# Column order of the modulated activations, and the order of work in the output-projection loop of a hybrid attention and MoE block

## The edit

1. xs gets another column order: column k * 128 + j of xs is column j * 8 + k of h2. The product that writes xs reads x2 with a stride of 8 elements and writes contiguous elements; the scale and shift rows are brought into the same order once. The transposes in `mix` and in `experts` then read 128 neighbouring columns instead of every eighth.
2. On ScalarE, in a step of `mix`, the copy of xT and the mixers' root move from before (the copy) and between (the root) to behind the Square and the root of x2.
3. On VectorE, the mean and the reciprocal of the next tile's mixers move from ahead of x2's to behind the product.

```diff
--- before.py
+++ after.py
@@ -1279,6 +1279,14 @@
         x_rows = T["x"].rearrange("b s d -> (b s) d")
         scale_in, shift_in, gain_in = xs[:, 1], x2[:, 1], term[:]
 
+        def by_chunk(ap):
+
+            return ap.rearrange("p (j k) -> p k j", k=KD)
+
+        def chunks(ap):
+
+            return ap.rearrange("p (k j) -> p k j", k=KD)
+
         def tiles(eng, step):
 
             step(0, 0)
@@ -1364,7 +1372,7 @@
                 pe.wait_ge(xs_ready, t + 1)
                 pe.wait_ge(x_copied, t)
                 for k in range(KD):
-                    ins = pe.transpose(turn[:, k // 4, (k % 4) * P:(k % 4 + 1) * P], xs[:, b, k::KD],
+                    ins = pe.transpose(turn[:, k // 4, (k % 4) * P:(k % 4 + 1) * P], xs[:, b, k * P:(k + 1) * P],
                                        ident)
                 ins.then_inc(x_turned, 1)
 
@@ -1448,8 +1456,6 @@
                                         g1row[:], ALU.mult, ALU.mult).then_inc(conv_gated, 1)
                 ve.wait_ge(conv_gated, t + 1)
                 ve.tensor_tensor(x2[:, b], x2[:, b], term[:], ALU.add).then_inc(x2_ready, 1)
-                if not (isinstance(t, int) and t == NT - 1):
-                    mixers_scale(t + 1, 1 - b)
                 ve.wait_ge(x2_squared, t + 1)
                 ve.tensor_scalar(xstat[:, b, 1:2], xstat[:, b, 0:1], 1 / D, EPS, ALU.mult, ALU.add
                                  ).then_inc(x2_step, 1)
@@ -1457,7 +1463,7 @@
                 ve.reciprocal(xstat[:, b, 1:2], xstat[:, b, 1:2]).then_inc(x2_step, 1)
                 ve.wait_ge(x2_scale, t + 1)
                 ve.wait_ge(st_xs[b], uses(t, b))
-                ve.scalar_tensor_tensor(xs[:, b], x2[:, b], xstat[:, b, 2:3], scrow[:],
+                ve.scalar_tensor_tensor(chunks(xs[:, b]), by_chunk(x2[:, b]), xstat[:, b, 2:3], chunks(scrow[:]),
                                         ALU.mult, ALU.mult).then_inc(x_scaled, 1)
 
             def logit(t, b):
@@ -1479,6 +1485,8 @@
                 if not isinstance(t, int) or t >= 2:
                     logit(t - 2, b)
                 add_conv(t, b)
+                if not last:
+                    mixers_scale(t + 1, 1 - b)
 
             def modulation():
                 spread = turn.rearrange("p a n -> p (a n)")
@@ -1486,9 +1494,9 @@
                 ve.wait_ge(mod_summed, 2)
                 ve.tensor_tensor(scale_in, scale_in, spread, ALU.add).then_inc(mod_read, 1)
                 ve.wait_ge(mod_read, 2)
-                ve.scalar_tensor_tensor(scrow[:], scale_in, 1.0, gain_in, ALU.add, ALU.mult)
+                ve.scalar_tensor_tensor(chunks(scrow[:]), by_chunk(scale_in), 1.0, by_chunk(gain_in), ALU.add, ALU.mult)
                 ve.wait_ge(mod_summed, 3)
-                ve.tensor_tensor(shrow[:], shift_in, spread, ALU.add).then_inc(mod_read, 1)
+                ve.tensor_tensor(chunks(shrow[:]), by_chunk(shift_in), by_chunk(spread), ALU.add).then_inc(mod_read, 1)
                 ve.wait_ge(mod_read, 3)
                 ve.wait_ge(ld_r, 16 * 4)
 
@@ -1536,16 +1544,16 @@
                 last = isinstance(t, int) and t == NT - 1
                 if not last:
                     mixers_in(t + 1, 1 - b)
-                if not isinstance(t, int) or t >= 1:
-                    copy_x(t - 1, 1 - b)
                 if not last:
                     act.wait_ge(m_reduced, t + 2)
                 act.wait_ge(x2_ready, t + 1)
                 act.activation(junk, x2[:, b], ACT.Square, accum_out=xstat[:, b, 0:1]).then_inc(x2_squared, 1)
+                act.wait_ge(x2_step, t * 2 + 2)
+                act.activation(xstat[:, b, 2:3], xstat[:, b, 1:2], ACT.Sqrt).then_inc(x2_scale, 1)
                 if not last:
                     mixers_scale(t + 1, 1 - b)
-                act.wait_ge(x2_step, t * 2 + 2)
-                act.activation(xstat[:, b, 2:3], xstat[:, b, 1:2], ACT.Sqrt).then_inc(x2_scale, 1)
+                if not isinstance(t, int) or t >= 1:
+                    copy_x(t - 1, 1 - b)
 
             mixers_in(0, 0)
             for k in range(2 * NCH):
@@ -1863,7 +1871,7 @@
                     pe.wait_ge(turn_act if g % 2 else turn_dve, r * (PAIRS * 3) + q * 3 + (1 + g // 2))
                     for j in range(2):
                         k = 2 * g + j
-                        at = slice(k, None, KD)
+                        at = slice(k * P, (k + 1) * P)
                         pe.transpose(turn[:, g % 2, 2 * j * P:(2 * j + 1) * P], xa[:, 0, at], ident)
                         ins = pe.transpose(turn[:, g % 2, (2 * j + 1) * P:(2 * j + 2) * P], xb[:, at], ident)
                     ins.then_inc(turned, 1)
@@ -1875,7 +1883,7 @@
                     pe.wait_ge(turn_act if g else turn_dve, r * (PAIRS * 3) + q * 3 + 3)
                     for j in range(4):
                         k = 4 * g + j
-                        ins = pe.transpose(turn[:, g, j * P:(j + 1) * P], xa[:, 1, k::KD], ident)
+                        ins = pe.transpose(turn[:, g, j * P:(j + 1) * P], xa[:, 1, k * P:(k + 1) * P], ident)
                     ins.then_inc(turned, 1)
 
             def gate_up(q, b, r):
```

## What the kernel has to compute

```python
def rms_norm(x, g):
    xf = x.astype(jnp.float32)
    y = xf * lax.rsqrt(jnp.mean(xf * xf, axis=-1, keepdims=True) + RMS_EPS)
    return (y * g.astype(jnp.float32)).astype(x.dtype)

def modulate(h, shift, scale):
    return h * (1.0 + scale[:, None, :]) + shift[:, None, :]
...
# reference(), from the mixers on: attn and conv are (1, 2048, 512) each
mixed = jnp.concatenate([rms_norm(attn, attn_out_g[l]), rms_norm(conv, conv_out_g[l])], axis=-1)
x = x + g1[:, None, :] * (mixed @ w_out[l])
h2 = modulate(rms_norm(x, norm2_g[l]), sh2, sc2)
x = x + g2[:, None, :] * hier_moe(h2, w_router_group[l], b_router_group[l], w_router_expert[l],
                                  b_router_expert[l], w_exp_gate[l], w_exp_up[l], w_exp_down[l])
...
# hier_moe: router logits of h2, the best group, the best two experts in it, then per expert
g_logits = (hf @ w_rg + b_rg).astype(jnp.float32)
e_logits = (hf @ w_re + b_re).astype(jnp.float32).reshape(T, N_GROUPS, EXPERTS_PER_GROUP)
...
xb = h_pad[tok]
a = jax.nn.silu(xb @ w_gate[e]) * (xb @ w_up[e])
return a @ w_down[e]
```

## Where the time went without the edit

| | |
|---|---|
| median of 3 runs | 1963.08 us (1960.35 to 1963.08) |
| profiled execution | 1963.08 us, span 1961.3 us |
| mean granted TensorE clock | 0.949 |
| busy: PE, DVE, ACT, POOL | 1765.6, 1218.6, 861.2, 885.3 us |
| `mix`, tile loop | about 1110 to 1320 us |
| `experts` | about 1360 to 1890 us |

### One profiled run, no edit

The page is one execution under the profiler, slowest core; times in us unless marked ns, Lnnn a source line. Parts: engine busy times, 40 slices in busy tenths (PEclk is TensorE's granted clock), DMA queues, the critical chain, the costliest instruction groups (busy, mean ns, idle before and its releaser), DMA issues. The chain is left out here.

```text
span 1961.3 us, 26589 instructions
## 1 busy us (share of the span) xinstructions
PE 1765.6 (90%) x8819; PEld 1464.3 (75%) x8820; DVE 1218.6 (62%) x1999; ACT 861.2 (44%) x1472; POOL 885.3 (45%) x903
## 2 busy tenths in 40 slices
PE   2999999996999999999995999983999999999970
PEld 2677878773777777777784788872999999999960
DVE  4697989867666666666652766656355555555544
ACT  3535454315677677676675332320222222222214
POOL 0032323112788788788795233323234343434320
PEclk8999999996999999999998999986999999999995
DMA  7656565540000000000003544324699999999948
GB/s 287 200 151 188 164 192 151 145 117 2 4 9 9 9 7 9 9 7 9 9 9 110 212 139 160 139 97 161 235 286 288 288 293 288 292 283 291 288 90 342
DMA packets 159264, 292.62 MB, mean 149 GB/s; under 512 B 24421, under 2 KB 106560, under 8 KB 150730
## 3 DMA queue, kind: packets, MB, share of 16 engines
q1 hardware_dynamic: 136586, 222.18, 32.5%
q0 software_dynamic: 20224, 69.22, 14.0%
q10 hardware_dynamic: 2368, 0.17, 0.1%
HBM read 230.71 MB, written 60.82 MB: 149 GB/s over the span
## 5 line engine op out<-in xcount | busy, mean ns | idle before, releaser
L1212 POOL TENSOR_TENSOR plo<-KR,phi 128x512 fp32r<-128x512 f32 (+1 forms) x320 | 353.1, 1123 | 44.7 <-ACT KR L1171 44.5
L1020 DVE TENSOR_REDUCE cmax<-tbank 128x1 f32<-128x512 f32 (+2 forms) x320 | 193.4, 605 | 107.0 <-PE tbank L835 101.8
L1170 ACT ACTIVATE phi<-tbank 128x512 fp32r<-128x512 f32 (+1 forms) x320 | 170.9, 534 | 142.6 <-PE tbank L884 138.1
L387 PE MATMUL pbank<-hhi,wslhi 128*128 128x512 f32 x512 | 206.8, 404 | 6.8 <-DVE wsllo L440 6.8
L387 PE MATMUL pbank<-hlo,wslhi 128*128 128x512 f32 x512 | 201.3, 393 | 0.0
L387 PE MATMUL pbank<-hhi,wsllo 128*128 128x512 f32 x512 | 201.2, 393 | 0.0
L331 POOL DMA_DIRECT2D wmod<-in_w_ada x64 | 48.4, 757 | 305.5 <-DVE macc L519 295.2
L1890 PE MATMUL ebank<-xTe,wg 128*128 128x192 f32 x1024 | 173.4, 328 | 1.8 <-DVE aT L1980 0.9
L1890 PEld LDWEIGHTS ebank<-xTe,wg 128*128 128x128 f32 x1024 | 169.5, 191 | 4.8 <-issue 1.3
L1890 PE MATMUL ebank<-xTe,wu 128*128 128x192 f32 x1024 | 171.6, 326 | 0.0
L1171 ACT ACTIVATE KR<-tbank 128x512 f32<-128x512 f32 (+1 forms) x320 | 169.2, 529 | 0.0
(11 more groups left out here) (286 smaller groups left out, 3814.1 us busy)
## 6 DMA issues: line engine op xcount, KB each, us to landing
wg<-in_w_exp_gate SPq DMA_DIRECT2D x32, 1024.0 KB, 6.5
wu<-in_w_exp_up SPq DMA_DIRECT2D x32, 1024.0 KB, 9.4
wd<-in_w_exp_down SPq DMA_DIRECT2D x32, 1024.0 KB, 5.4
wraw<-in_w_in SPq DMA_DIRECT2D x60, 512.0 KB, 4.1
wmod<-in_w_ada POOLq DMA_DIRECT2D x64, 256.0 KB, 3.4
xt<-in_x SPq DMA_DIRECT2D x4, 2048.0 KB, 10.4
wada<-in_w_ada SPq DMA_DIRECT2D x4, 2048.0 KB, 18.8
mixed<-mix_dram SPq DMA_DIRECT2D x16, 512.0 KB, 4.4
```

The source lines that it names most:

```text
L387: ins = pe.matmul(out, w[:, S % 3, k], h[:, n % 2, k], start=k == 0 and j == 0, stop=k == KD - 1 and j == 2)
L1020: W(ve.tensor_reduce(cmax[:, i % 2, n:n + 1], plain[:, chunk % 2, 0:w], AX.X, ALU.max), plain_read)
L1170: A(act.activation(step_of(phi, m), scores[:, m % 2, j * P:512], ACT.Exp), phi_done)
L1212: po.tensor_tensor(step_of(plo, m), step_of(probs, m), step_of(phi, m).bitcast(F32), ALU.subtract).then_inc(plo_done, 1)
```

## Measured

Change in run time: +2.5%.

| | before | after |
|---|---|---|
| median | 1962.01 us (1960.35 to 1963.08, 4 runs) | 2009.61 us (2009.22 to 2013.87, 4 runs) |
| ratio | | 1.0248, 95% interval 1.023 to 1.0266 |
| span of the profiled execution | 1961.3 us | 2008.9 us |
| mean granted TensorE clock | 0.949 | 0.939 |
| end of `mix` (the first cast of `route` starts) | 1323.54 us | 1371.35 us |

The account below looks back on a forecast made before the run. The prediction took TensorE, busy for all of the 14.02 us of a tile, as the bound, so only its waits count. It summed 1963 + 14 + 9 + 1 = 1987 us, 8 times in 10 between 1974 and 1997.

Parts of the forecast that it names:

- the new order gains nothing and costs about 1 us of waiting per tile, 14 us in all: Tile loop of `mix`: xT's copy ends at about 1217.2, router loads stood at 1216.25; about 1.0 us in 14 tiles, 14 us.
- the strided product adds about 9 us: VectorE's product in `mix`, reading x2 at a stride of eight elements, grows by about 0.67 us on the same chain: 9 us.
- The separate term of 1 us for the two strided rows at the start: At the start, the two strided rows add about 1 us.
- the transposes gain nothing from contiguous columns: Transposes: 0.86 ns a column strided, 0.85 contiguous, so no gain; rival, 512 transposes shortened by 28 us, 1935 us, chance 0.04.
- the sum is 1987 us: Whole kernel: 1963 + 14 + 9 + 1 = 1987 us; slower 0.92, the same 0.04, faster 0.04.

## Looking back

### Why the prediction was wrong: the chain was right, the clock was left out

The main cause: VectorE's mean and reciprocal of the next tile's mixers moved behind the product that writes xs. ScalarE's copy of xT, now last in its step, has to wait for them, and TensorE's router matmuls wait for the copy. With the mean alone put back, and everything else of the change kept, the kernel took 1964.99 us, 0.1% above the 1961.85 us of the kernel before and 44.6 us below the changed one. That ScalarE's copy comes last is the other half of this chain; the copy put back first, with VectorE's move kept, was not run.

By the medians the loss falls into three parts, each added to the one before (47.8 us against the 1961.85 us of the kernel before in these runs, 47.6 us beside its own runs of before):

| kernel | us | adds | one tile | clock |
|---|---|---|---|---|
| before | 1961.85 | | 14.02 us | 1.00 |
| the order of work alone | 1975.83 | 14.0 | 14.78 us | 1.00 |
| the whole change, TensorE's wait filled with six matmuls | 1988.66 | 12.8 | 15.67 us | 1.00 |
| the whole change | 2009.61 | 21.0 | 17.26 us (nine of 13) | 0.90 |

- **That the new order gains nothing and costs about 1 us of waiting per tile, 14 us in all: the mechanism was right, the exact figure in part luck.** The order alone cost 14.0 us, with a wait of 0.90 us between TensorE's weight loads in each tile. The prediction followed the copy of xT link by link through VectorE and ScalarE, and the copy ended 7.2 us behind the convolution's product, where the prediction had 7.3. But a tile grew by only 0.76 us, which makes 9.9 us in the 13 tiles from the third on; the rest lay at the ends of the stage and in the scatter of the runs, and the prediction had no term for it.
- **That the strided product adds about 9 us: the mechanism was right, the term was too small.** The product was sized at 1.95 us, from the one reduction that reads with a stride. That reduction's neighbouring reads lie 512 bytes apart, the product's 32, so it was a distant stand-in. The product took 2.17 us against 1.28 us, 0.89 us more, and a tile with it is 0.89 us longer (15.67 - 14.78). That is 12.8 us in all, and it counts only because the product stands on the chain to TensorE: with the column order changed alone, the kernel took 1964.02 us (ratio 0.9998 to 1.0017). The separate term of 1 us for the two strided rows at the start was low as work, 1.9 us more on VectorE (2.17 and 2.21 us instead of 1.23 and 1.22). Whether it cost time no run separates: the 2.2 us that the column order alone added are within the noise.
- **That the transposes gain nothing from contiguous columns: right in the time, wrong in one part.** The weight loads did get shorter (191 ns to 145 ns), but eight transposes in `experts` took 1.04 us as before, and everything behind `mix` took 637.6 us instead of 637.8, so no time came back that could be measured. The page "Advanced Engine Details and Errata" of the Trainium skill (section "SBUF Cachelines") says that reads which change their 16-byte line each time pay a penalty. The traces before and after agree for VectorE's product (1.28 to 2.17 us) and for the loads; the pace of the transposes shows no such penalty.
- **That the sum is 1987 us: this is the step that failed.** It took each wait at its own length and left TensorE's clock at its full level. With TensorE's wait filled by six matmuls whose result is thrown away, the changed kernel kept its clock and took 1988.66 us, so the sum was close for a kernel that keeps its clock (2.8 us too little for the columns, 1.2 us too much in the starting time). The changed kernel also had, in nine of the 13 tiles from the third on, about 3.4 us at the lower level of 1.2 GHz, beginning some 1.6 us after TensorE had taken up work again; pairs of matmuls of 512 columns then started 0.86 us apart instead of 0.45 us. That is 1.6 us per tile (17.26 - 15.67). In three tiles the slow stretch was about twice as long (18.9 us), and in one there was none: that tile took 15.67 us, just as with the wait filled, which prices the slow stretch a second time. In all the clock cost 21.0 us, the largest of the three parts and the one that put the time outside the range.

The page "TensorE: Matmul & The Clock Gate" of the Trainium skill (section "HAM oscillation — how this bites in real kernels") tells of a kernel that loses the full clock again at every step of its loop, because TensorE waits in each for a transfer, about 3 to 5 us. The trace agrees in kind: a mean of 0.90 in most tiles instead of 1.00, with 0.50 in one stretch. It differs in two ways: here 1.4 us of idle matmuls were enough, and one tile in 13 kept its clock.

The profile before could have warned of it. The loop ran at a clock of 1.00 with TensorE busy for 14.02 of 14.02 us, so any forecast of a wait in every tile was a forecast for a state in which the trace had no tile to show. Where TensorE was mostly idle, from 1319.32 to 1333.34 with 3.63 of 14.02 us busy, the same profile had a clock of 0.50. A second case, with the clock lost, was due beside the sum: the range ended at 1997 us and had no room for it.

What stays open: at which length of wait the clock begins to fall. It stayed with 0.90 us between the weight loads (0.48 us between the matmuls) in each tile, and fell with 1.82 us (1.40 us), but not every time: the tile that kept it waited just as long, 1.39 us. Nothing between the two lengths was run, nor was such a wait without the router's narrow matmuls behind it, so the length alone is not shown to decide.

### What to carry to other kernels

Before moving a small operation behind a large one on an in-order engine, follow who waits for the small one. Here two operations of 0.16 and 0.17 us, moved behind a product, stood in the way of a copy on a second engine and of matmuls on a third. Where TensorE is busy throughout a loop, price a new wait in two cases: its own length alone, as the wait of 0.90 us turned out here, and its own length with a stretch at half clock behind it, as that of 1.82 us did. Let the range of the forecast hold both. If such a wait can't be removed, matmuls whose result is thrown away can be cheaper than idle time (21 us here).

### What the runs showed of the hardware that was not expected

- A wait of 1.82 us between weight loads in a loop that was otherwise dense brought a stretch at a clock of 0.50 in 12 of the 13 tiles from the third on, about 3.4 us long in nine and about twice that in three, while a wait of 0.90 us in each tile brought none.
- With the columns of the operand that a transpose loads as weights 4 bytes apart instead of 32, a weight load of 128 x 128 f32 took 145 ns instead of 191 ns, and the pace of the transposes in `experts` did not change: eight in 1.04 us.
- A product of 128 x 1024 f32 on VectorE with one input read at a stride of 32 bytes took 2.17 us instead of 1.28 us. With both inputs read so (the scale row, made once) it took the same 2.17 us.
